# A tenth 2 MB slot for expert weights: a fourth down matrix in the staging buffer of a two-layer mixture-of-experts trunk

### What is the reference?

```python
for layer in range(DEPTH):
    hn = rms_norm(h, norm_mix[layer])
    mix = even_mixer(...) if layer % 2 == 0 else conv_mixer(...)
    h = h + mix
    h = h + hier_moe(rms_norm(h, norm_ffn[layer]), ...)   # top 1 of 4 groups, top 2 of its 8 experts

def expert_block(args):          # for every expert e, its tokens xb
    hb = jax.nn.silu(xb @ w_g[e]) * (xb @ w_u[e])
    return hb @ w_d[e]
```

### What does the change do?

Down matrices get four homes instead of three: the three slots of the ring and the first 4096 columns of `stage`. Expert n's down matrix now goes to home n % 4. To free these columns, `xT`, `turned`, `over_sel` and `over_selw` move to `keep`, and the other small tiles move up in `stage`. In the steady part the down matrix of expert n + 1 is loaded behind gate and up of expert n; expert 30 has no down load behind it, and expert 31 has its own, so the last loads of a layer are gate, up 30; gate, up 31; down 31. Before a layer's experts start, down of expert 3 is loaded too: in layer 0 between gate and up of expert 2, once the mixer has read what lay in `stage`; in layer 1 between gate and up of expert 0, once all of layer 0's down matrices are read. The waits of the convolution's loads follow the new places.

```diff
+DLAG = 4
...
+        down_slot = stage[:, 0:SLOT]
+        xT = [keep[:, 4096 + 1024 * b:5120 + 1024 * b].rearrange("p (k j) -> p k j", k=KD) for b in range(2)]
+        turned = [keep[:, 6144 + 384 * b:6528 + 384 * b] for b in range(2)]
...
+        def down_at(l, v):
+
+            return down_slot if v == LAG else ring[:, (FIRST_SLOT[l] + 3 * v + 2) % SLOTS, :]
+
+        def down_turns(l, n):
+
+            return (n // DLAG + 1 + l * (NE // DLAG)) * 16
...
+            def load_down(l, n):
+                load_dn(l, n, down_at(l, n % DLAG), ld_down[n % DLAG])
...
                     if l == 1 and u == 0:
+                        sp.wait_ge(ES[0]["down_done"], NE)
+                        load_down(1, LAG)
                         sp.wait_ge(b_done, 4)
...
                     if l == 0 and u == 2:
+                        sp.wait_ge(ssm_ready, CHW)
+                        sp.wait_ge(pT_done, HEADS)
+                        load_down(0, LAG)
                         sp.wait_ge(out0_done, 3)
...
-                    sp.wait_ge(ES[l]["down_done"], n - LAG + 1)
-                    load_dn(l, n, d, ld_down[u])
+                    ahead = n + 1 if n < NE - 2 else n
+                    if n != NE - 2:
+                        sp.wait_ge(ES[l]["down_done"], ahead + 1 - DLAG)
+                        load_down(l, ahead)
...
-                    for j, (freed, count) in enumerate((("gu_done", 2), ("down_done", 2), ("gu_done", 1), ("gu_done", 1),
-                                                        ("down_done", 1), ("gu_done", 0))):
-                        sp.wait_ge(ES[0][freed], NE - count)
+                    for j, (freed, count) in enumerate((("gu_done", 30), ("down_done", 31), ("gu_done", 31), ("gu_done", 31),
+                                                        ("down_done", 29), ("gu_done", 32))):
+                        sp.wait_ge(ES[0][freed], count)
                         conv_tile(j)
+                    sp.wait_ge(ES[0]["down_done"], 30)
                     for j in range(2):
-                        if j == 1:
-                            sp.wait_ge(ES[0]["down_done"], NE)
...
-                    pe.wait_ge(ld_down[u], turns * 16)
-                    down(S, n, n % 2, d)
+                    pe.wait_ge(ld_down[n % DLAG], down_turns(l, n))
+                    down(S, n, n % 2, down_at(l, n % DLAG))
```

More of the change, by code:

```diff
@@ L118, in build @@
         zeros = scr[:, 18176:18688]
[L120 to L132, removed]
+        z_sb = stage[:, 4096:4608].rearrange("p (b t) -> p b t", b=2)
+        zc = stage[:, 4608:5124].rearrange("p (b t) -> p b t", b=2)
+        cv = stage[:, 5124:5636].rearrange("p (b t) -> p b t", b=2)
+        down_slot = stage[:, 0:SLOT]
+        xT = [keep[:, 4096 + 1024 * b:5120 + 1024 * b].rearrange("p (k j) -> p k j", k=KD) for b in range(2)]
+        turned = [keep[:, 6144 + 384 * b:6528 + 384 * b] for b in range(2)]
+        hid = [stage[:, 4096 + 128 * b:4224 + 128 * b] for b in range(2)]
+        rows = [stage[:, 4352 + 256 * b:4608 + 256 * b] for b in range(2)]
+        selw = stage[:, 4864:5888].rearrange("p (t j) -> p t j", t=NT)
+        gate = stage[:, 5888:5952].rearrange("p (t e) -> p t e", t=NT)
+        rank = stage[:, 5952:6016].rearrange("p (t e) -> p t e", t=NT)
+        over_sel = keep[:, 7680:7744].rearrange("p (t j) -> p t j", t=NT)
+        over_selw = keep[:, 7744:8000].rearrange("p (t j) -> p t j", t=NT)
         sel = [keep[:, 7168 + 256 * b:7424 + 256 * b].rearrange("p (t j) -> p t j", t=NT) for b in range(2)]
-        rt = stage[:, 5056:5568]
+        rt = stage[:, 6016:6528]
         lg = rt[:, 0:80].rearrange("p (t n) -> p t n", t=NT)
@@ L202, in build @@
         gu_half = [sem(f"gu_half{l}") for l in range(LAYERS)]
-        ld_down = [sem(f"ld_down{u}") for u in range(LAG)]
+        ld_down = [sem(f"ld_down{v}") for v in range(DLAG)]
         ld_over = [sem(f"ld_over{l}") for l in range(LAYERS)]
@@ L213, in slots @@
             s = FIRST_SLOT[l] + 3 * u
-            return s % SLOTS, (s + 1) % SLOTS, (s + 2) % SLOTS
+            return s % SLOTS, (s + 1) % SLOTS
+        def down_at(l, v):
+            return down_slot if v == LAG else ring[:, (FIRST_SLOT[l] + 3 * v + 2) % SLOTS, :]
+        def down_turns(l, n):
+            return (n // DLAG + 1 + l * (NE // DLAG)) * 16
         def before(eng, s, n, lag, per=1):
@@ L306, in load_dn @@
             def load_dn(l, e, d, landed):
-                sp.dma_start(ring[:, d, :], w_down[l][:, bass.ds(e, 1), :]).then_inc(landed, 16)
+                sp.dma_start(d, w_down[l][:, bass.ds(e, 1), :]).then_inc(landed, 16)
+            def load_down(l, n):
+                load_dn(l, n, down_at(l, n % DLAG), ld_down[n % DLAG])
             def conv_tile(j):
@@ L316, in over @@
             def over(l, n, u):
-                g, up, d = slots(l, u)
+                g, up = slots(l, u)
+                d = down_at(l, n % DLAG)
                 turns = n // LAG + 1 + l * ((NE - u + LAG - 1) // LAG)
@@ L333, in over @@
                         sp.wait_ge(ld_gu[u][half], turns * 32)
-                    sp.wait_ge(ld_down[u], turns * 16)
+                    sp.wait_ge(ld_down[n % DLAG], down_turns(l, n))
                     body(0, 0)
@@ L363, in _ @@
                         sp.wait_ge(pv_done, 1)
-                    load_dn(l, n, d, ld_down[u])
+                    load_down(l, n)
                     if l == 0 and u == 1:
@@ L509, in down @@
                         last = pe.matmul(bank[3][c * CAP:(c + 1) * CAP, 0:256], turned[b][:, f * CAP:(f + 1) * CAP],
-                                         ring[:, d, f * D + c * 256:f * D + c * 256 + 256], start=(f == 0), stop=(f == 3))
+                                         d[:, f * D + c * 256:f * D + c * 256 + 256], start=(f == 0), stop=(f == 3))
                 last.then_inc(S["down_done"], 1)
@@ L527, in body @@
                     last.then_inc(O["gather_done"], 1)
-                    g, up, d = slots(l, OVER_N % LAG)
+                    g, up = slots(l, OVER_N % LAG)
                     gate_up(O, m, xT[1][:, :, 0:CAP], (g, up))
                     turn(O, m, 0, over_selw)
-                    down(O, m, 0, d)
+                    down(O, m, 0, down_at(l, OVER_N % DLAG))
                     add_back(O, m, 0, False, False)
```

### What does the profiler show before the change?

How to read it: one execution, slowest core, us unless ns; L and a number is a source line. 1 busy time by engine, 2 the same in 40 slices (tenths; PEclk the granted TensorE clock), 3 DMA queues, 4 the chain that set the end, 5 groups by cost and what they waited for, 6 DMA issues and landing times.

```text
span 1206.1 us, 20543 instructions
## 1 busy us (share of the span) xinstructions
PE 899.8 (75%) x9278; PEld 550.1 (46%) x9278; DVE 218.2 (18%) x498; ACT 143.2 (12%) x334; POOL 56.9 (5%) x55
## 2 busy tenths in 40 slices
PE   8979999766666766766679999976666665766665
PEld 6657566433333433333348865643333333333332
DVE  7984341000000000000022214100000000000001
ACT  4324121000000000000010002100000000000000
POOL 3662000000000000000000000000000000000000
PEclk9978989788988788788879999989888889888887
DMA  9333859999999999999997544899999999999995
GB/s 352 114 140 122 366 223 424 422 423 423 421 423 421 424 422 421 423 424 423 423 390 306 209 164 185 368 422 423 423 422 423 422 421 421 423 422 423 423 422 246
DMA packets 61647, 440.07 MB, mean 365 GB/s; under 512 B 6385, under 2 KB 8433, under 8 KB 20465
## 3 DMA queue, kind: packets, MB, share of 16 engines
q1 hardware_dynamic: 61552, 438.67, 88.0%
HBM read 437.60 MB, written 1.05 MB: 364 GB/s over the span
## 4 chain that ended last, share of the span: by engine, by line
SPq 62%; PE 27%; DMA 6%; DVE 2%; issue 1%; DVEq 1%; ACT 0%; ACTq 0%
SPq L300 50%; SPq L307 11%; PE psum L780 7%; DMA ring<-in_w_expert_up 5%; PE psum L479 3%; PE psum L595 3%; PE psum L431 2%; PE psum L577 2%; PE psum L463 2%; PE psum L509 1%; PE psum L758 1%; PE psum L792 1%; DMA ring<-in_w_in_even 1%; PE psum L724 1%; PE psum L499 1%
## 5 line engine op out<-in xcount | busy, mean ns | idle before, releaser
L479 PE MATMUL psum<-ring,stage 128*32 128x256 f32 x4096 | 325.2, 473 | 258.2 <-DMA ring<-in_w_expert_up 131.9
L479 PEld LDWEIGHTS psum<-ring,stage 128*32 128x32 f32 x4096 | 157.2, 130 | 411.5 <-issue 208.5
L948 DVE TENSOR_TENSOR stage<-stage,psum 128x128 f32<-128x128 f32 x64 | 18.4, 288 | 768.0 <-ACT stage L1302 768.0
L509 PE MATMUL psum<-ring,stage 128*32 128x256 f32 x2048 | 125.0, 385 | 8.8 <-DMA ring<-in_w_expert_down 7.4
L509 PEld LDWEIGHTS psum<-ring,stage 128*32 128x32 f32 x2048 | 60.7, 110 | 64.2 <-issue 17.1
L1302 ACT ACTIVATE stage<-psum 128x128 f32<-128x128 f32 x64 | 17.7, 277 | 569.4 <-PE psum L479 569.4
L780 PE MATMUL psum<-keep,ring 128*128 128x256 f32 x384 | 83.1, 379 | 0.8 <-DVE keep L823 0.8
L780 PEld LDWEIGHTS psum<-keep,ring 128*128 128x128 f32 x384 | 72.9, 190 | 11.1 <-DVE keep L823 1.2
L499 PE MATMUL psum<-stage 32*128 32x256 f32 x1024 | 76.0, 412 | 1.0 <-ACT stage L1313 1.0
L463 PEld LDWEIGHTS psum<-keep 128*128 128x128 f32 x512 | 66.7, 211 | 16.7 <-issue 16.7
L463 PE MATMUL psum<-keep 128*128 128x128 f32 x512 | 72.3, 300 | 0.6 <-DVE keep L930 0.6
(11 more groups left out here) (211 smaller groups left out, 561.5 us busy)
## 6 DMA issues: line engine op xcount, KB each, us to landing
ring<-in_w_expert_gate SPq DMA_DIRECT2D x128, 1024.0 KB, 30.3
ring<-in_w_expert_up SPq DMA_DIRECT2D x128, 1024.0 KB, 31.5
ring<-in_w_expert_down SPq DMA_DIRECT2D x64, 2048.0 KB, 31.8
ring<-in_w_in_conv SPq DMA_DIRECT2D x6, 2048.0 KB, 22.6
ring<-in_w_in_even SPq DMA_DIRECT2D x2, 2048.0 KB, 13.7
ring<-in_w_out_even SPq DMA_DIRECT2D x2, 2048.0 KB, 10.9
ring<-in_w_out_conv SPq DMA_DIRECT2D x2, 2048.0 KB, 19.7
ring<-in_w_in_even SPq DMA_DIRECT2D x2, 1536.0 KB, 16.4
```

The source lines that it names most:

```text
L479: last = pe.matmul(bank[0][c * CAP:(c + 1) * CAP, 0:256], x[:, k, :], both[:, k, :, c * P:(c + 1) * P], start=(k == 0), stop=(k == KD - 1))
L509: last = pe.matmul(bank[3][c * CAP:(c + 1) * CAP, 0:256], turned[b][:, f * CAP:(f + 1) * CAP], ring[:, d, f * D + c * 256:f * D + c * 256 ...
```

### How long did it take before?

| what | value |
|---|---|
| median of 3 runs | 1204.93 us (1199.6 to 1207.48) |
| profiled execution | 1207.86 us, span 1206.1 us |
| PE busy | 899.8 us (75%) |
| moved by DMA | 440.07 MB, mean 365 GB/s |
| expert weights, by issue | gate x128 and up x128 of 1024 KB, down x64 of 2048 KB |
| chain that ended last, by engine | SPq 62%, PE 27%, DMA 6%, DVE 2% |
| mean granted clock | 0.887 |

### Faster or slower?

The kernel now needs 0.72% less time.

| kernel | median | runs | ratio to the kernel before, 95% interval |
|---|---|---|---|
| before | 1204.62 us (1199.6 to 1207.48) | 4 | |
| after | 1196.59 us (1196.51 to 1197.41) | 4 | 0.9928 [0.9909, 0.9947] |

The ratio says 8.7 us less (6.4 to 11.0); the difference of the medians is 8.0 us.

What follows compares the result with a forecast made beforehand. The prediction took weight transfer at 423 GB/s to bound both expert stages. Moving one down matrix per layer into a pause saves 2 x 4.96 = 9.9 us: 1204.93 - 9.9 = 1195.0 us, range 1189.5 to 1200.5.

Steps and rivals of the forecast that it cites:

- Transfer sets the pace, and a tenth slot does not quicken it: In both expert stages the weights' transfer at 423 GB/s sets the pace; one slot more cannot quicken that rate.
- One matrix at that rate is 4.96 us, in both layers: One 2.10 MB down matrix per layer moves into a queue pause at 423 GB/s, saving 2 x 4.96 = 9.9 us.
- The load fits into the pause and pushes nothing back: Down 3 should land inside layer 0's mixer pause and stand ahead of layer 1's; moved small tiles add no wait.
- The tail could cost up to 1 us a layer at the low clock: At each layer's end, 2.6 us remain for expert 31's first half; at 3.40 us up to 1 us is lost.
- A denser tail could keep the clock up and return as much: At each layer's end, a clock staying high through the denser tail would return as much as the possible 1 us loss.
- The loss of 12 us that was named as the other side: Early loads delay up 2 (layer 0) and up 0 (layer 1) 5 us each, tails 1 us worse, no gain: about 1217 us.

### Why was the prediction right, and which side remarks missed?

Here gate, up and down n are the matrices of expert n. The stretch of a layer runs from the issue of gate 3, the first load after the mixer's pauses, to TensorE's start on the second half of gate and up 31, and its tail follows.

The main cause: one down matrix of 2.10 MB in each layer is now transferred in a pause of the DMA queue while the mixer runs, so the stretch in which transfer sets the pace is shorter by 4.77 us in layer 0 (433.56 to 428.79) and 4.86 us in layer 1 (433.68 to 428.82). Together these are 9.6 us in the traces; the timed runs show 1204.62 to 1196.59 us, ratio 0.9928, 8.7 us (6.4 to 11.0). With everything of the change but the early loads the stretch of layer 1 was back at 433.69 us and the kernel took 1204.55 us against 1205.98 before; with the early loads and the old order of the last loads it took 1196.92 us.

Point by point:

- **Transfer sets the pace, and a tenth slot does not quicken it.** It held. The rate was 421 to 424 GB/s in nearly every full slice before and after, and the fourth home without an early load, moved small tiles included, left the stretches as they were (433.5 and 433.69 us). By the Trainium skill, DMA: Bandwidth & Descriptors, Specifications, the fabric's ceiling is 435 GB/s, and the trace agrees with 423 just under it. The same table's limit of about 358 GB/s for HBM per core is half of a stack's 716 GB/s, one core's share of two; it did not bind here, where one core alone drew 423 GB/s for 380 us.
- **One matrix at that rate is 4.96 us, in both layers.** The sum was 9.9 us; the traces show 4.77 and 4.86, a little less, and no run shows where the 0.1 to 0.2 us went. With the early load in layer 0 alone the kernel took 1201.69 us, with stretches of 428.95 and 433.84 us, so each layer brings its own 4.7 to 4.9 us and nothing is given back later. Leaving out 2.03 MB of loading in each layer in the old kernel, which moves nothing, shortened the stretches to 428.87 and 428.92 us: the bytes behind the pause count, not the slots.
- **The load fits into the pause and pushes nothing back.** It held. In layer 0 down 3 was issued at 129.40 us, right behind gate 2, since its two waits were over by then. Up 2 came 29.9 us after gate 2 both before and after. Between the two the queue moved 10.4 MB instead of 8.3. In layer 1 up 0 came 28.9 us after gate 0 instead of 29.5, and the queue moved 9.2 MB between them instead of 7.1. The row by which the prediction told this pause, 660 to 670 us, cannot show the load: the queue had run dry by 662 us, and its 183 GB/s after, instead of 11, are nearly all up 0's. The Trainium skill, DMA: Bandwidth & Descriptors, Anatomy of one DMA — SWDGE (gpsimd) path, says that a semaphore wait is spent on the issuing sequencer and never on the DMA engines. The trace of this SyncE queue agrees: between 129.8 and 158.3 us nothing is issued, yet the transfers in front, 10.4 MB, go on and run out only near the end of the wait (26 GB/s from 155 to 160 us). So a load put ahead of such a wait cost the queue nothing here; how long a load the pause would bear was not tried.
- **The tail could cost up to 1 us a layer at the low clock.** This loss did not come. The second halves of experts 30 and 31 did start 10.06 us apart in layer 0 (593.45 to 603.51), as forecast. Expert 30's half ran at the slow pace, which is 3.64 us and not the 3.40 taken for it, yet down 30 ended at 601.08 us, the first half of expert 31 took only 1.91 us, and TensorE still waited 0.70 us for the second half of up 31. In the kernel with the new order alone the wait was gone (both halves in one group from 604.95 us), but its second half began at about 606.8 us, 433.5 us behind gate 3, no later than before.
- **A denser tail could keep the clock up and return as much.** The first part was seen: in both layers of the three kernels with the new order of the last loads, the first half of gate and up 31 took 1.87 to 1.91 us, and in the three with the old order 2.57 to 3.56 us. It bought nothing by itself, as TensorE then waits for the second half's transfer, and over whole executions the mean granted clock is lower with the new order (0.867 to 0.881 against 0.887 to 0.900). Whether time came back behind that is open. The tail of layer 0, from the second half of gate and up 31 to the end of the last add-back, took 11.61 us in the one profiled execution of the kernel before and 8.51 after. But with the old order it took 8.52 us in the kernel with the early loads, and 608.23 + 1.15 - 600.85 = 8.53 us in the old kernel with fewer bytes. So the old order does not always have the slow tail, and with one profiled execution of each kernel nothing shows whether the new one prevents it. These 3.1 us are most of why the two spans differ by 11.3 us where the stretches give 9.6 and the medians 8.0.
- **The loss of 12 us that was named as the other side** needed the early loads to push up 2 and up 0 back by 5 us each. The unmoved interval of 29.9 us in layer 0, the 28.9 us instead of 29.5 in layer 1 and the shorter stretches rule that out.

Open is a small thing: the new order and fourth home alone read 0.9988 [0.9978, 0.9999] against before, some 1.4 us at the edge of what can be measured. Neither streaming stretch has it; between the two profiled executions the tails differ, by 3.1 and 0.7 us, which is where a faster clock would show, but beside the early loads the order adds nothing visible (0.9928 with the new order, 0.993 with the old).

### What carries over to other kernels?

When a stage is paced by transfer, a further buffer slot is worth the bytes that it lets the queue bring during an earlier pause, divided by the streaming rate, once for each pause (4.96 us by that rule, 4.77 and 4.86 measured); here it was worth nothing in the steady part. Price it by the rate of a full slice, and look in the queue's timeline for a wait behind which the DMA share falls to nothing for at least that long. To test such a price, leave the same bytes out of the old kernel and compare the streaming stretch, from the queue's restart to the last arrival, instead of whole spans: the stretches were 433.5 to 433.84 us wherever the matrix was loaded inside them and 428.66 to 428.95 us wherever it was not, over six kernels, while the rest of the span moved by several microseconds.

### What did the runs show of the hardware?

- The same work takes different times outside the streaming stretches. Gate 3 of layer 0 was issued at 171.98, 173.35 and 173.37 us in the profiled executions of the three kernels without layer 0's early down 3, and at 171.91, 174.72 and 175.03 us in the three with it: a spread of 3.1 us, with the lowest values of the two groups alike. In the last two of the six the delay was there before the early load, as the first expert's gate was issued at 111.73 and 111.99 us instead of the kernel before's 110.34.
- TensorE's pace differs from group to group of the same work. The 32 matmuls of half a gate and up took 1.93 us in 48 of the 101 groups that the timeline of the kernel before shows apart, and up to 3.64 us in the others, 1.9 times as long, which fits its two clocks of 2.4 and 1.2 GHz; in the kernel before, granted clocks of 0.63 and 0.69 stand over 600 to 620 us, where the slow group lies and TensorE had been busy for only 6 to 8 of every 10 us. The busy share alone does not tell which clock is granted: in the kernel after, TensorE was busy for 8.39 us from 590 to 600 us at a clock of 0.64, and for 8.08 us in the next 10 us at 1.00.
- The order of the loads moved the mean granted clock and not the time. It was 0.867 to 0.881 in all 19 executions of the three kernels that load down n + 1 behind expert n's gate and up, and 0.887 to 0.900 in all 24 on record of the three that load down n there. Where transfer sets the pace this costs nothing: the stretches with the early loads are 428.79 and 428.82 us at the lower clock and 428.66 and 428.86 at the higher. Why the clock is lower stays open.
- Moving the activations of the experts from one buffer to another, and one down matrix in four into the buffer that held them, left the matmuls' and transfers' pace as it was: in the kernel after, down took 382 ns for one matmul from the ring and 382 from the staging buffer, against 385 before, and the median from issue to landing was 31.9 and 32.2 us, against 31.8.
